# Last expert's result writes on SyncE, one retention head's steps a tile later, rotary over two tiles

## The edit

SyncE, in place of GpSimd, issues the four result writes of each block of the last expert, on a semaphore of their own; GpSimd waits for it before the gathers. Steps 0 to 3 of retention head 1 come one tile later. The six rotary operations of a pair of tiles are divided: three at the second tile, three at the tile after it.

```diff
@@
-        RET_AT[_s + _i] = (2 * _g + _i // 4, _i % 4)
+        RET_AT[_s + _i + (_g == 0 and _i >= 4)] = (2 * _g + _i // 4, _i % 4)
@@ SyncE, end of each layer
-                for e in range(NE - SETS, NE):
+                for e in range(NE - SETS, NE - 1):
                     n = sp.value_load(nblk[0:1, e:e + 1], min_val=1, max_val=NB_MAX)
                     sp.reg_add(cnt, cnt, n)
-                    if e == NE - 2:
-                        sp.reg_mov(before_last, cnt)
+                sp.reg_mov(before_last, cnt)
+                sp.reg_mov(row, cnt)
...
+                n = sp.value_load(nblk[0:1, NE - 1:NE], min_val=1, max_val=NB_MAX)
...
+                with sp.Fori(0, n):
+                    c = sp.snap(cnt)
+                    g = sp.snap(row)
+                    sp.wait_ge(y_done, c + 1)
+                    for h in range(NQ):
+                        sp.dma_start(ybuf[bass.ds(g * BLK, BLK), 256 * h:256 * (h + 1)],
+                                     yrow[(NE - 1) % SETS][BLK * h:BLK * (h + 1), :])\
+                            .then_inc(last_out, 16)
+                    sp.reg_add(cnt, cnt, 1)
+                    sp.reg_add(row, row, 1)
@@ GpSimd
-                for e in range(ROUNDS * SETS, NE):
+                for e in range(ROUNDS * SETS, NE - 1):
                     write_results(slice(e, e + 1), e % SETS)
+                nb = pl.value_load(nblk[0:1, NE - 1:NE], min_val=1, max_val=NB_MAX)
+                pl.reg_add(cnt, cnt, nb)
+                pl.reg_add(late, late, nb)
+                lw = pl.snap(late)
+                pl.wait_ge(last_out, lw * (16 * NQ) + 16)
@@ ScalarE, result copy
+                        if last:
+                            lw = ac.snap(late)
+                            ac.wait_ge(last_out, lw * (16 * NQ) + 16)
                         ac.activation(yrow[p], bank[4][:, 0:256], ACT.Copy).then_inc(y_done, 1)
@@ VectorE
                     dv.tensor_tensor(a, a, C("cos"), ALU.mult).then_inc(rot_link, 1)
+
+                def rotate_rest(kind, j):
+
+                    buf = rqv if kind == "rq" else rk
+                    a, b = buf[:, j, :], buf[:, j + 1, :]
                     dv.tensor_tensor(b, b, C("cos"), ALU.mult).then_inc(rot_link, 1)
                     W(rot_link, 48, turned[0] - 2)
@@
+                    before, k = PLAN[n - 1][:2]
+                    if before in ("rq", "rk") and k % 2 == 1:
+                        rotate_rest(before, k - 1 if before == "rq" else (k - 1) % 4)
                     split_low(n, True)
```

More of the change, by code:

```diff
@@ L455, in program @@
         last_kept = sem("last_kept")
+        last_out = sem("last_out")
         cmb = sem("cmb")
@@ L475, in _ @@
             sp.reg_mov(before_last, 0)
+            row, layer_base = sp.alloc_register("sp_row"), sp.alloc_register("sp_layer_base")
             dram = {"in": w_in, "bra": w_branch_a, "brb": w_branch_b, "out": w_out}
@@ L574, in _ @@
                     follow(slice(e - SETS, e - SETS + 1), e, e % SETS)
-                for e in range(NE - SETS, NE):
+                for e in range(NE - SETS, NE - 1):
                     n = sp.value_load(nblk[0:1, e:e + 1], min_val=1, max_val=NB_MAX)
                     sp.reg_add(cnt, cnt, n)
-                    if e == NE - 2:
-                        sp.reg_mov(before_last, cnt)
+                sp.reg_mov(before_last, cnt)
+                sp.reg_mov(row, cnt)
+                if l > 0:
+                    sp.reg_sub(row, row, layer_base)
+                else:
+                    sp.reg_mov(layer_base, cnt)
+                n = sp.value_load(nblk[0:1, NE - 1:NE], min_val=1, max_val=NB_MAX)
+                if l == 0:
+                    sp.reg_add(layer_base, layer_base, n)
+                with sp.Fori(0, n):
[8 more added lines that the diff above has]
+                    sp.reg_add(row, row, 1)
         @block.gpsimd
@@ L612, in _ @@
             glob = pl.alloc_register("pl_row")
+            late = pl.alloc_register("pl_late")
+            pl.reg_mov(late, 0)
             written = [pl.alloc_register(f"pl_written{p}") for p in range(SETS)]
@@ L978, in _ @@
             ac.sem_inc(row_done, 1)
+            ac.sem_inc(last_out, 16)
+            late = ac.alloc_register("ac_late")
+            ac.reg_mov(late, 0)
             cnt = ac.alloc_register("ac_blocks")
@@ L1161, in _, with expert @@
                 take_rows()
-                def expert(done, p):
+                def expert(done, p, last=False):
                     nb = ac.value_load(nblk[0:1, done], min_val=1, max_val=NB_MAX)
@@ L1172, in expert @@
                         ac.wait_ge(y_out[p], w * (16 * NQ) + 16)
+                        if last:
+                            lw = ac.snap(late)
+                            ac.wait_ge(last_out, lw * (16 * NQ) + 16)
                         ac.activation(yrow[p], bank[4][:, 0:256], ACT.Copy).then_inc(y_done, 1)
                         ac.reg_add(cnt, cnt, 1)
-                        ac.reg_add(written[p], written[p], 1)
+                        if last:
+                            ac.reg_add(late, late, 1)
+                        else:
+                            ac.reg_add(written[p], written[p], 1)
                 with ac.Fori(0, ROUNDS) as i:
@@ L1180, in _ @@
                 for e in range(ROUNDS * SETS, NE):
-                    expert(slice(e, e + 1), e % SETS)
+                    expert(slice(e, e + 1), e % SETS, e == NE - 1)
         @block.vector
```

## What the kernel has to compute

```python
def retention(q, k, v, g):              # 4 heads of 256
    q, k = rotary(q, pos), rotary(k, pos) * R_QK_DIM ** -0.5
    ...                                 # scores * decay, @ v, RMS norm, * silu(g)

def rotary(x, pos):
    ...
    return jnp.concatenate([x1 * cos - x2 * sin, x1 * sin + x2 * cos], axis=-1)

def hier_moe(x, norm_g, w_rg, w_re, w_gate, w_up, w_down):
    ...                                 # 32 experts, each row goes to two of them
    return (jax.nn.silu(xblk @ w_gate[e]) * (xblk @ w_up[e])) @ w_down[e]
    ...
    return x + y

for l in range(DEPTH):
    x = mixer_layer(x, ...)
    x = hier_moe(x, ...)
```

## The kernel as it stood

| what | value |
|---|---|
| median of three runs | 2226.32 us |
| profiled execution, its own time | 2228.41 us |
| its span | 2226.8 us |
| TensorE busy, matmuls | 1947.2 us (87%) |
| VectorE / ScalarE / GpSimd busy | 887.9 / 651.0 / 235.1 us |
| TensorE idle at the turn to layer 2, longest wait | 19.5 us |
| first chunk in layer 1: first issue / first split by ScalarE | at 6.69 / at 24.40 us |

### Its profile

The page is one execution under the profiler, slowest core; times in us unless marked ns, Lnnn a source line. Parts: engine busy times, 40 slices in busy tenths (PEclk is TensorE's granted clock), DMA queues, the critical chain, the costliest instruction groups (busy, mean ns, idle before and its releaser), DMA issues. The chain is left out here.

```text
span 2226.8 us, 47735 instructions
## 1 busy us (share of the span) xinstructions
PE 1947.2 (87%) x18402; PEld 1354.2 (61%) x18403; DVE 887.9 (40%) x2055; ACT 651.0 (29%) x1249; POOL 235.1 (11%) x445
## 2 busy tenths in 40 slices
PE   6999999999897987896589999999997998967873
PEld 4777677788754554553367776777886555534441
DVE  4685565445421211121348755844454221211112
ACT  3346654233211110111234466432322111111110
POOL 2000000000011211121300000000000222211122
PEclk9999999999998998998789999999999999988996
DMA  8522122224699999999822221121355999999994
GB/s 278 201 82 76 38 77 76 76 76 153 270 388 423 421 424 422 421 424 420 305 67 76 77 76 65 69 95 57 133 224 206 395 422 425 422 420 424 422 420 156
DMA packets 130408, 540.12 MB, mean 243 GB/s; under 512 B 20672, under 2 KB 22912, under 8 KB 110704
## 3 DMA queue, kind: packets, MB, share of 16 engines
q1 hardware_dynamic: 110624, 497.06, 55.6%
q0 software_dynamic: 19456, 41.77, 5.6%
q10 hardware_dynamic: 240, 0.09, 0.0%
HBM read 512.92 MB, written 28.05 MB: 243 GB/s over the span
## 5 line engine op out<-in xcount | busy, mean ns | idle before, releaser
L860 PE MATMUL bank<-hT_r,ring_r 128*128 128x512 f32 x1632 | 534.9, 401 | 12.1 <-DVE ring_r L1275 7.5
L860 PEld LDWEIGHTS bank<-hT_r,ring_r 128*128 128x128 f32 x1632 | 310.2, 190 | 94.4 <-issue 28.6
L860 PE MATMUL bank<-X_r,ring_r 128*128 128x512 f32 x816 | 321.0, 393 | 0.0
L641 POOL DMA_DIRECT2D results_by_slot<-work x384 | 190.7, 497 | 894.3 <-ACT work L1173 839.4
L1509 DVE TENSOR_TENSOR PT<-PT,bank 128x128 f32<-128x128 f32 x96 | 27.6, 288 | 600.8 <-ACT PT L1169 600.8
L1275 DVE TENSOR_TENSOR ring_r<-ring,ring_r 128x1024 fp32r<-128x1024 f32 x166 | 201.7, 1222 | 133.4 <-ACT ring_r L1025 130.0
L905 PE MATMUL bank<-hn,PT 128*32 128x256 f32 x3136 | 192.8, 385 | 3.5 <-DVE PT L1473 3.5
L1025 ACT ACTIVATE ring_r<-ring 128x1024 fp32r<-128x1024 f32 x166 | 172.8, 1052 | 56.5 <-PE bank L860 35.4
L946 PE MATMUL bank<-mix,S 128*32 128x256 f32 x2176 | 140.0, 414 | 42.0 <-DMA mix<-in_w_up 41.9
L860 PEld LDWEIGHTS bank<-X_r,ring_r 128*128 128x128 f32 x816 | 155.3, 190 | 34.1 <-issue 3.6
L946 PE MATMUL bank<-ring,S 128*32 128x256 f32 x1984 | 126.4, 412 | 42.8 <-DMA ring<-in_w_up 37.9
(11 more groups left out here) (196 smaller groups left out, 2497.6 us busy)
## 6 DMA issues: line engine op xcount, KB each, us to landing
ring<-in_w_in SPq DMA_DIRECT2D x28, 2048.0 KB, 8.2
ring<-in_w_up SPq DMA_DIRECT2D x22, 2048.0 KB, 29.4
ring<-in_w_gate SPq DMA_DIRECT2D x22, 2048.0 KB, 26.9
ring<-in_w_down SPq DMA_DIRECT2D x22, 2048.0 KB, 32.2
mix<-in_w_down SPq DMA_DIRECT2D x22, 2048.0 KB, 32.9
down<-in_w_down SPq DMA_DIRECT2D x20, 2048.0 KB, 32.1
mix<-in_w_up SPq DMA_DIRECT2D x20, 2048.0 KB, 30.9
mix<-in_w_gate SPq DMA_DIRECT2D x20, 2048.0 KB, 26.9
```

Source lines behind the costliest of these rows:

```text
L641: pl.dma_start(ybuf[bass.ds(g * BLK, BLK), 256 * h:256 * (h + 1)], yrow[p][BLK * h:BLK * (h + 1), :]).then_inc(y_out[p], 16)
L860: ins = pe.matmul(ps[:, :], stationary, moving, start=first and j == 0, stop=last and j == 2)
```

## Expected

At the turn from layer 1 to layer 2 TensorE idles while results, gathers, combines and norms form the chain. Terms: 17 - 6.8 - 3 - 1 = plus 6 us, giving 2232 us, range 2221 to 2241.

## On the chip

New time over old: 1.0019, so close to no change.

The changed kernel took 2231.24 us (median of 20 runs, 2229.14 to 2236.1), the kernel before 2227.78 us (20 runs): ratio 1.0019, 95% interval 1.0013 to 1.0025, so 3.5 us slower. The profiled execution has a span of 2229.1 us.

What follows compares the result with a forecast made beforehand.

Steps and rivals of the forecast that it cites:

- The main cause: Turn from layer 1 to 2: SyncE waits for the last expert's result before layer 2's loads; first combine 19 us late.
- slower by over 0.2%: Whole kernel: the outcome of a time more than 0.2% above the kernel before, chance 0.58.
- the band of 0.2%: Whole kernel: the outcome of a time within 0.2% of the kernel before, chance 0.23.
- The size of the turn: Turn from layer 1 to 2: first combine 19 us late, about 2 us given back by landed gathers, plus 17 us.
- The way to 2221 us: Turn: key columns land 8 us after first issue, combine only about 7 us late, 2221 us; no separate chance given.
- Head 1's later steps: Mixers: a tile of slack removes TensorE's 3.4 us wait per layer for head 0's output, minus 6.8 us.
- The result writes themselves: SyncE's issue of the result writes: about 1 us faster per layer, real at the end of the program, minus 1 us.
- the divided rotary: Mixers: weight splits get in between the rotary's parts; perhaps 3 of 8.5 us of waits for ring_r go.
- The forecast of the sum: Whole kernel: turn, head 1's steps, rotary and writes together, plus 6 us.

## Afterwards

### Why the prediction was right, and the step that missed

**The main cause, foreseen and shown.** The kernel became 0.19% slower (2227.78 to 2231.24 us, interval 0.13% to 0.25%): a loss of some 17 us at the turn from layer 1 to layer 2 outweighs a gain of some 12 us in the two mixers. The loss arises because SyncE now waits for layer 1's last expert result before it issues layer 2's first weight chunk, and ScalarE and VectorE have the split of that chunk ahead of the squares and the combines. The chunk's split began 26.2 us behind the last result copy, the first combine 30.7 us behind it instead of 9.3, and TensorE's wait at the turn grew from 19.5 to 38.5 us. Adding only that wait of SyncE to the kernel before, with GpSimd still writing the results, cost 14 us (2226.7 to 2240.7). Putting the writes back on GpSimd gave 2214.9 us. Keeping the late loads but splitting the chunk behind the norms gave 2215.8 us. The two ends of the chain, either of them cut, free nearly the whole loss. The time and this cause were foreseen; the chances fit less well: 0.58 stood on slower by over 0.2%, and the result lies just inside the band of 0.2%, which had 0.23.

**The size of the turn.** The prediction took the chunk's time from layer 1 (17.7 us from first issue to first split; 20.4 measured, and 18.0 in the kernel before with SyncE's wait alone), let the first combine begin 28 us behind the copy (30.7 measured) and gave back 2 us for combines that find their data landed. From the first combine to the first mixer matmul it was 26.5 us before and 22.9 after, so 3.6 came back. Together plus 17 was forecast; from the last copy to the first mixer matmul the way grew by 17.8 us, or by 19.7 against the kernel with the writes put back on GpSimd, whose turn ran as before and took 33.95 us instead of 35.8.

The way to 2221 us, which the prediction named as the strongest rival, had the chunk land 8 us after its first issue; 20.4 was measured. It also had a slip: with the prediction's own times (1094.5 for the first issue, 8 for the landing, 4.6 for the split) the first combine would then start at 1107.1 us, 9.6 us late and not 7, which gives about 2223 us.

**A term left out.** The late loads also have a good side. From the copy two blocks ahead to the last copy of layer 1, the last expert's stretch, it took 21.4 to 22.5 us in the three kernels that issue the chunk early (the kernel before, the one with head 1's later steps alone, the one with the writes put back on GpSimd) and 20.3 to 20.9 in the three that issue it late, about 1.2 us less on average. In the kernel before, TensorE waited 0.86 us there for a weight, and the last copy waited for a result write to land and began 0.87 us behind its matmuls; in the changed kernel it began 0.25 us behind them, and TensorE had no such wait. That the chunk's traffic is the reason is likely, but not shown.

The Trainium skill, PSUM — Partial Sum Buffer, section Engine vs sequencer instructions, says that the queues of ScalarE, VectorE and GpSimd are strict FIFO. The trace agrees: VectorE stood idle for 27.84 us ahead of its part of the split, and only then ran the combines that stand behind it in its program, four in a row and without a wait for a gather, though the first gather had been issued at 1085.01 us and the last by 1094.8.

**Head 1's later steps.** Forecast minus 6.8 from two waits of 3.4 us, measured alone minus 6.3 us by the medians (2226.7 to 2220.4, ratio 0.9973). The waits went away, as forecast, but that the size fits is in part luck: two terms that the forecast left out nearly cancel. TensorE's waits for the scaled softmax rose by 3.3 us (7.3 to 10.6), and a stretch at half clock behind the wait in layer 1, which had cost 2.5 us (last section), is gone: 6.8 + 2.5 - 3.3 = 6.0.

**The result writes themselves.** Forecast about 1 us sooner at the end of the program. From the last result copy to the end of the span the profiles have 35.8 us with GpSimd (35.3 to 36.2 in the four kernels that have it so) and 34.2 with SyncE (in both): 1.6 us. At the turn, start and issue show a gain: copy end to first issue 0.19 instead of 0.65 us, four issues in 1.82 instead of 2.25. From the copy to the first gather this makes 0.8 us, at the turn and at the end of the program alike; the other 0.8 at the end lies behind the first gather, and no run here explains it.

The Trainium skill, DMA: Bandwidth & Descriptors, section Specifications, gives a first-byte latency of about 0.6 us for SyncE's path and 1 us for GpSimd's. This trace does not show that difference behind the last issue, where the first gather came 2.33 us later with SyncE and 2.21 with GpSimd. This stretch also holds the rest of the transfer and the hand-over to GpSimd; for the time until the gather the measurement decides.

**The step that failed: the divided rotary.** The prediction gave it minus 3 us and expected them from the 8.5 us in which TensorE waited for the low halves of split weights. Those waits hardly moved (8.2 after). The six rotary operations, 4 us in a row, stood ahead of the attention unit's copy and softmax on VectorE, and TensorE waited for the scaled softmax: 7.3 us before, 10.6 with head 1's steps moved and the rotary whole, 3.5 with both. Of the 7.1 us that went, some 5.3 had stood in the kernel before and 1.8 had come with the moved steps. The division was worth 5.5 us on top of the moved steps (2220.4 against 2214.9, a difference that is known to a few us only). What it is worth without the moved steps no run shows.

**Sum as measured:** 17.8 to 19.7 at the turn, - 1.2 in the last expert, - 6.3, - 5.5, - 1.6 at the end: plus 3.2 to 5.1, against 3.5 in the medians. The forecast of the sum, plus 6, was 2.5 above the medians; the rotary alone is a miss of that size, and the misses of the other terms, up to some 3 us, cancel.

### What to carry to other kernels

An engine that issues transfers keeps its program order too: before it gets a new job with a wait in it, read what stands behind that job, and follow those loads to the first engine that has them ahead of critical work. A prefetch that was free can become the longest chain; moving its consumer to a later place was worth as much here as restoring the early load (2215.8 against 2214.9 us). When a step is moved to take away a collision, look for the waits that it makes elsewhere: here the moved steps took away 6.8 us of waits and added 3.3. And ask of each long block of work on an engine what stands behind it: the rotary was priced by the weight splits, and the softmax behind it was what TensorE waited for.

### What the runs showed that was not expected

The same 3.4 us wait for head 0's output in the two layers of the kernel before had different prices. In layer 1 TensorE's granted clock fell from full to half (2.4 to 1.2 GHz) while the engine stood idle, and came back some 7 us later; in layer 2, through the same wait, it stayed full. The four score matmuls behind the wait took 3.75 us in layer 1 and 1.96 in layer 2:

```profile
262.30 3.75 PE L760 MATMUL bank<-mix 128*128 128x512 f32 x4 [3.40 <-DVE mix L1412]
```

```profile
1358.36 1.96 PE L760 MATMUL bank<-mix 128*128 128x512 f32 x4 [3.39 <-DVE mix L1412]
```

Stretches of time: length in us, then of TensorE busy us and number of matmuls, granted clock, DMA share, GB/s:

```profile
258.00:261.00 3.00, 0.91 (x18) 0.95 0.00 0
261.00:264.00 3.00, 1.70 (x2) 0.50 0.02 5
264.00:267.00 3.00, 3.00 (x6) 0.50 0.00 0
267.00:270.00 3.00, 3.00 (x13) 0.91 0.00 0
```

```profile
1355.00:1358.00 3.00, 0.00 (x0) 1.00 0.00 0
1358.00:1361.00 3.00, 2.64 (x8) 1.00 0.00 0
```

The copies of the two tiles around the wait lay 14.5 us apart in layer 1 and 12.0 in layer 2; in the changed kernel, 8.4 in both, with the wait gone and head 1's scores a tile later. The two layers of the kernel before do the same work there, so the lower clock cost 2.5 us on top of 3.4. Why it fell the one time and not the other, no run here settles.
